# Token differences, vectors and the receptance projection of an RWKV-7 layer as one stage, worked in four token pieces with eight resident weight tiles

## Chip, core and metric

The kernel runs on one core of one Trainium2 chip (trn2). The metric is the device time of that core in microseconds (us), from the first instruction to the last, as the median of several runs.

## What is computed

Two layers of a decoder are run for 1024 prompt tokens and for 8 sequences of 4 new tokens. Layer 0 is attention and layer 1 is RWKV-7 time mixing, and each ends with a gated convolutional feed-forward part. All is float32. The change touches only the entrance of layer 1's mixer:

```python
xp_in = rms_norm(xp, norm_mix_pre[1])                    # h below, for prompt and samples
x_prev = jnp.concatenate([shift_prev[:, None, :].astype(h.dtype), h[:, :-1]], axis=1)
xx = x_prev - h
xr, xw, xk, xv, xa, xg = (h + xx * mix[j] for j in range(6))
r = xr @ w_r
k = xk @ w_k
v = xv @ w_v
```

`shift_prev` is zero for the prompt and `state_shift` for the samples; the last row of `h` is an output (`shift_p`, `shift_s`). The other projections (rank 64 and 160 for decay, gate and `a`, then `k`) and the recurrence come after.

## The kernel before

All activations lie transposed: 128 features on the partitions, `KD` = 8 tiles of features, and `T` = 1056 columns, 1024 prompt tokens and 32 sample tokens. One such array is [128, 8, 1056] float32, 4224 KB. At this point of the program `x` is the residual stream; it lies in the tensor that the profile calls h, and `h`, the normed stream, lies in the one that the profile calls oT. `x` is kept in four groups of 264 columns, each 256 prompt columns and 8 sample columns, while `h` has the prompt first (`GROUPS` = 4, `GP` = 256, `GW` = 264, `NS` = 32).

The program is a row of stages. A `Stage` opens tiles in SBUF and PSUM, gives each engine its own instruction list, and ends with a barrier of all engines: no engine starts on the next stage before the slowest has finished this one. Inside a stage each engine runs its list in order and semaphores order the engines among themselves. Loads are issued by SyncE (SP) and stores of whole arrays by ScalarE (ACT), so they are in two different DMA queues, and both are served by the same 16 DMA engines.

Four stages matter here.

- `stage_rwkv_vectors` ("vec"). SP loads 13 parameter vectors as rows (13 DMAs of 8 rows of 512 bytes), the shift state (8 rows of 4 KB) and the first weight tile of `w_r`. GpSimd fills `B` (spread_heads). VectorE makes `h` from `x`, gain and `K.rstd`, one feature tile at a time, and the differences `xx` one tile behind it. TensorE turns the rows, the state, `B` and the last tokens (`ends`) with transposes, and VectorE copies the results to `V` (the vectors), `E`, `prev` and `last_row`. SP stores the two parts of `last_row` and waits for them before the stage ends.
- `stage_linear` "rr", the receptance projection. ACT stores `x` to DRAM (`S.x`, s_x in the profile). VectorE mixes `m = h + xx * mix`, 24 operations of 352 columns. TensorE multiplies: output tile by output tile (8), three chunks of 352 columns (`NCH`, `CW`), eight feature tiles deep. Weight tiles alternate between two buffers. The first is `w0`, the tensor w_up_first, which the stage ahead has filled; the second is loaded by the stage itself. VectorE takes each result out of PSUM. When the seventh tile is done, SP loads the first weight tile of the next stage into `w0` (the `follow` argument).
- `stage_linear` "rv", the value projection, of the same form. Here ACT first stores `z`, the receptance (`S.r`, s_r in the profile), and its sample rows, which TensorE turns first. Its first weight tile is in `w0` already.
- `stage_lora` "lw", "lg" and "la" come next, with stores of one 4224 KB array at the start of each.

An output tile of a projection is 24 matmuls, each a [128, 128] weight against 352 columns. The profile shows each float32 matmul as two records, called halves below, so a tile is 48 halves.

Of the kernel before, what the change touches and what calls it, by code (L numbers as in the profile page):

```python
# [21 lines left out]
P = 128  # L22
# [2777 lines left out]
def stage_rwkv_vectors(nc, K, I, x, h, xx, V, E, B, prev, O, follow):  # L2800


    n_vec = len(VECTORS)
    with Stage(nc, "vec") as s:
# [4 lines left out]
        tp = s.ps("tp", [P, n_vec * KD])  # L2809
        tq = s.ps("tq", [P, KD, NB])  # L2810
        tr = s.ps("tr", [1 + NB, KD, P])
        te = s.ps("te", [P, KD, 16])
        made, spread, followed, scaled, shifted = (s.sem(n) for n in ("made", "spread", "followed", "scaled", "shifted"))
        loaded, turned, taken, picked, stored = (s.sem(x) for x in ("loaded", "turned", "taken", "picked", "stored"))
        block = s.block()
        src = [I.rk_mix[0][j] for j in range(6)] + [x[0] for x in (I.rk_w0, I.rk_a0, I.rk_k_k, I.rk_k_a)]
        src += [I.rk_r_k[0].rearrange("h n -> (h n)"), I.rk_ln_w[0], I.rk_ln_b[0]]

# [10 lines left out]
        def _(sp):  # L2829
# [3 lines left out]
            for dst_w, dram in follow:  # L2833
                sp.dma_start(dst_w, dram).then_inc(followed, 16)
# [3 lines left out]
            sp.wait_ge(taken, 4)  # L2838
# [4 lines left out]
            sp.wait_ge(followed, 16 * len(follow))  # L2843

        @block.tensor
        def _(pe):
            pe.wait_ge(made, 2)
# [3 lines left out]
            pe.wait_ge(loaded, 16 * (n_vec + 1))  # L2851
            pe.wait_ge(picked, 2)
            pe.transpose(tp[:, :], rows[:, :], K.ident[0:n_vec * KD, 0:n_vec * KD]).then_inc(turned, 1)
            for k in range(KD):
                last = pe.transpose(tq[:, k, :], state[:, k * P:(k + 1) * P], K.ident[0:NB, 0:NB])
            last.then_inc(turned, 1)
# [3 lines left out]

        @block.vector
        def _(dve):
            def shift(k):
                dve.wait_ge(scaled, 2 * k + 2)
                hs, xs = (t[:, k, SEQ:T].rearrange("p (b t) -> p b t", b=NB) for t in (h, xx))
                dve.tensor_tensor(xx[:, k, 1:SEQ], h[:, k, 0:SEQ - 1], h[:, k, 1:SEQ], ALU.subtract)
                dve.tensor_scalar(xx[:, k, 0:1], h[:, k, 0:1], -1.0, None, ALU.mult)
                dve.tensor_tensor(xs[:, :, 1:NQ], hs[:, :, 0:NQ - 1], hs[:, :, 1:NQ], ALU.subtract).then_inc(shifted, 1)

            for k in range(KD):  # L2870
# [4 lines left out]
                if k >= 1:  # L2875
                    shift(k - 1)
# [1212 lines left out]
```

## Time and profile before

| | |
|---|---|
| Median of 3 runs | 4913.31 us (4912.76 to 4915.94) |
| Profiled execution, span | 4914.5 us |
| TensorE busy | 4297.6 us, 87% |
| VectorE busy | 2830.5 us, 58% |
| ScalarE busy | 1090.6 us, 22% |
| All data moved by DMA | 463.30 MB, mean 94 GB/s |
| First instruction of the vector stage | 2638.13 us |
| First matmul of the receptance projection | 2668.43 us |
| First matmul of the value projection | 2787.27 us |

The profile is one execution; its span of 4914.5 us is 1.2 us over the median and inside the range of the runs. Times in the rows below are from the start of that span. A wait is of interest here only if it ends last before TensorE goes on, or before a barrier opens. The DMA share is the mean over 16 DMA engines, and a DMA's time to landing runs from its issue to its semaphore.

### The profile page before, as it was taken

How to read it: one execution, taken by the hardware profiler on the slowest of the kernel's cores; microseconds unless marked ns; L12 is line 12 of the kernel's file. 1: busy time of each engine (PE TensorE's matmuls, PEld its weight loads, DVE VectorE, ACT ScalarE, POOL GpSimd, SP SyncE). 2: the span in 40 equal slices, each digit the busy share in tenths (PEclk: the TensorE clock that was granted, in tenths of full speed). 3: DMA queues.
4: the chain of work that ended last, by engine and by line, in shares of the span. 5: the costliest groups of instructions: out<-in, count | busy, mean ns of one | idle time of the engine just before them, and what ended most of it. 6: DMA issues, size and time to landing. Idle time of an engine off the chain costs nothing. (4 is left out here: it accounts for less than half of the span.)

```text
span 4914.5 us, 82625 instructions
## 1 busy us (share of the span) xinstructions
PE 4297.6 (87%) x32966; PEld 3202.7 (65%) x32966; DVE 2830.5 (58%) x4027; ACT 1090.6 (22%) x2027; POOL 315.6 (6%) x443
## 2 busy tenths in 40 slices
PE   7998889877777989999996999688886879999998
PEld 5565335444434568887995655377784558888897
DVE  3798666289931455555445122479886355555454
ACT  1200555344431112222000011122222012222100
POOL 0000000400044000000000000022220000000000
PEclk9999999899978999999998999799997889999999
DMA  3012000299966011112442231422213211111343
GB/s 101 22 39 63 2 1 1 69 333 353 374 202 185 33 46 43 43 43 61 130 122 80 71 111 65 156 61 59 59 38 155 81 50 43 43 43 34 102 132 123
DMA packets 553336, 463.30 MB, mean 94 GB/s; under 512 B 77346, under 2 KB 472138, under 8 KB 548827
## 3 DMA queue, kind: packets, MB, share of 16 engines
q1 hardware_dynamic: 522210, 409.36, 26.5%
q10 hardware_dynamic: 21088, 32.80, 2.0%
q0 software_dynamic: 9728, 16.80, 1.2%
q8 instruction: 220, 3.60, 0.3%
q14 instruction: 90, 0.73, 0.0%
HBM read 397.01 MB, written 61.71 MB: 93 GB/s over the span
## 5 line engine op out<-in xcount | busy, mean ns | idle before, releaser
L346 PE MATMUL proj_acc<-hT,oT 128*128 128x352 f32 x864 | 258.7, 463 | 6.2 <-SPq L320 6.2
L346 PEld LDWEIGHTS proj_acc<-hT,oT 128*128 128x128 f32 x864 | 165.6, 192 | 99.7 <-SPq L320 7.1
L550 DVE TENSOR_SCALAR_CACHE_REDUCE oT<-scores,proj_cand 128x384 bf16<-128x384 f32 (+1 forms) x186 | 164.4, 943 | 1.1
L2285 ACT ACTIVATE fup_c<-fup_c 128x1072 f32<-128x1072 f32 x44 | 48.3, 1097 | 504.6 <-DVEq L2333 504.6
L3253 POOL TENSOR_TENSOR scan_om<-scan_low,scan_level 128x512 f32<-128x512 f32 x80 | 131.2, 1652 | 391.3 <-PE scan_u L3335 294.4
L1261 DVE MAX8 sstick_best<-vtok 32x8 f32<-32x4100 f32 x32 | 141.1, 4409 | 0.0
L1264 DVE MATCH_REPLACE8 vtok<-sstick_best,vtok 32x4100 f32<-32x4100 f32 x32 | 140.8, 4401 | 0.0
L2485 PE MATMUL fdown_acc<-hidden,h 128*128 128x176 f32 x792 | 124.7, 317 | 9.1 <-SPq L2459 9.1
L2485 PE MATMUL fdown_acc<-hidden,oT 128*128 128x176 f32 x792 | 124.1, 316 | 9.2 <-SPq L2459 9.2
L1174 ACT ACTIVATE sstick_kT<-sstick_tp 128x512 f32<-128x512 f32 x248 | 127.7, 597 | 2.2 <-PE sstick_tp L1067 1.8
L2485 PEld LDWEIGHTS fdown_acc<-hidden,h 128*128 128x128 f32 x792 | 121.6, 193 | 9.5 <-SPq L2459 9.5
L2485 PEld LDWEIGHTS fdown_acc<-hidden,oT 128*128 128x128 f32 x792 | 121.1, 193 | 9.8 <-SPq L2459 9.6
L2332 DVE SCALAR_TENSOR_TENSOR fup_c<-fup_u,taps,fup_c 128x1072 f32<-128x1072 f32 x88 | 117.4, 1334 | 13.5 <-DVE fup_c L2331 4.5
L2331 DVE SCALAR_TENSOR_TENSOR fup_c<-fup_u,taps,fup_c 128x1072 f32<-128x1072 f32 x88 | 117.5, 1335 | 12.2 <-DVE fup_c L2330 5.2
L2359 DVE TENSOR_TENSOR fup_u<-rstd,fup_acc_c 128x512 f32<-128x512 f32 x44 | 30.3, 688 | 162.3 <-PE fup_acc_c L2239 162.3
L1837 DVE SCALAR_TENSOR_TENSOR mixed<-xx,vectors,oT 128x352 f32<-128x352 f32 (+1 forms) x128 | 69.9, 625 | 69.6 <-PEq L95 69.6
L2282 ACT ACTIVATE fup_u<-fup_acc_a 128x512 f32<-128x512 f32 x44 | 26.3, 598 | 351.9 <-PE fup_acc_a L2239 351.9
L3335 PE MATMUL scan_u<-scan_Tm,scan_om 64*64 64x64 f32 x2560 | 95.0, 233 | 10.4 <-DVE scan_TT L3665 6.9
L2239 PE MATMUL fup_acc_a<-oT,w_up_first 128*128 128x264 f32 x352 | 85.0, 396 | 21.4 <-ACTq L2271 21.4
L2346 DVE TENSOR_TENSOR fup_u<-rstd,fup_acc_c 128x528 f32<-128x528 f32 x44 | 31.0, 705 | 124.8 <-PE fup_acc_c L2239 124.8
L2066 PE MATMUL ro_acc<-receptance,ro_w 128*128 128x352 f32 x336 | 102.8, 459 | 0.0
L2066 PE MATMUL aout_acc<-oT,aout_w 128*128 128x352 f32 x336 | 102.8, 459 | 0.0
(684 smaller groups left out, 9784.4 us busy)
## 6 DMA issues: line engine op xcount, KB each, us to landing
fup_w<-in_ffn_w_up SPq DMA_DIRECT2D x66, 512.0 KB, 5.0
oT<-in_ffn_w_down SPq DMA_DIRECT2D x48, 704.0 KB, 4.8
h<-in_ffn_w_down SPq DMA_DIRECT2D x48, 704.0 KB, 4.7
scores<-in_cache_sb_k SPq DMA_DIRECT2D x128, 256.0 KB, 6.0
qb<-in_cache_sb_k SPq DMA_DIRECT2D x128, 256.0 KB, 6.1
qi<-in_cache_sb_v SPq DMA_DIRECT2D x128, 256.0 KB, 6.0
ka<-in_cache_sb_v SPq DMA_DIRECT2D x128, 256.0 KB, 6.0
w_up_first<-in_ffn_w_up SPq DMA_DIRECT2D x22, 512.0 KB, 3.9
```

Of the source, the lines that this page charges most:

```text
L346: last = pe.matmul(acc[u][0:m, c, 0:CW], w[u][:, k, 0:m], hT[:, k, c * CW:(c + 1) * CW], start=(k == 0), stop=(k == KD - 1))
L550: self.mark(dve.tensor_scalar(self.junk[:, at:at + (CHOOSING[t] + 1) * P], score, at_least, 0.0, ALU.is_ge, ALU.add, accum_out=self.count[ ...
L1174: act.activation(kT[:, p % 2, :, i % 4, (i // 4) * P:(i // 4 + 1) * P], tp[t % 3][:, :].rearrange("p (f n) -> p f n", f=HP), ACT.Copy).the ...
L1261: link(dve.max(best[:, :], score))
L1264: link(dve.match_replace(score, best[:, :], score, LOW))
L2066: last = pe.matmul(acc[:, u % RING, 0:CW], w[n][:, k, :], src[:, k, cols(c)], start=k == 0, stop=k == KD - 1)
L2239: last = pe.matmul(acc[n][:, g, 0:GW], weights[:, k, :], moving[:, k, g * GW:(g + 1) * GW], start=begin and k == 0, stop=k == HK - 1, skip ...
L2331: link(dve.scalar_tensor_tensor(out=c, in0=ubuf[u][:, 1:1 + CO], scalar=tap[1], in1=c, op0=ALU.mult, op1=ALU.add))
L2332: link(dve.scalar_tensor_tensor(out=c, in0=ubuf[u][:, 2:2 + CO], scalar=tap[2], in1=c, op0=ALU.mult, op1=ALU.add))
L2485: last = pe.matmul(bank[n], weights[:, k, :], moving[:, k, :], start=begin and k == 0, stop=k == DOWN_K - 1, skip_group_check=True)
L3253: pool.tensor_tensor(om[:, heads(g), :], low2[:, heads(g), 0, :], level[:, l, :].unsqueeze(1).to_broadcast(full), ALU.mult).then_inc(om_re ...
L3335: last = pe.matmul(spot(h, c, False), om[half(c), h, :], Tm[half(c), h, :], start=True, stop=True, skip_group_check=True)
```

## The change

The stages "vec" and "rr" become one, `stage_receptance`. The 1056 columns are worked in four pieces of 256, 256, 256 and 288 columns. For each piece VectorE makes `h` (8 operations), the differences of all feature tiles (one operation of 8x256), and the mix (8 operations) into one of two piece buffers `m`; TensorE multiplies the piece with all eight output tiles; ACT takes the results out of four PSUM banks. All eight weight tiles of `w_r` stay in SBUF: one in `w0`, two in `ranks` (the space of the three LoRA weights), five in new tiles. The vectors are turned ahead of the multiplication, and ACT, no longer VectorE, takes them; the first mix waits for them (`vectors_taken`). The last tokens are turned behind the last matmul. The store of `x` to `S.x`, which stood at the start of "rr", is ACT's first instruction in the joint stage. The value projection gets no first weight tile any more (`None` in place of `w0`): it has two tiles of its own and loads both.

```diff
-def stage_rwkv_vectors(nc, K, I, x, h, xx, V, E, B, prev, O, follow):
+def stage_receptance(nc, K, I, x, h, xx, z, V, E, B, prev, O, w_r, spare_w, x_save):
...
+    PIECES = GROUPS
+    RING = 4
+    bounds = [(g * GP, (g + 1) * GP if g < GROUPS - 1 else T) for g in range(GROUPS)]
+    loads = column_loads(w_r, KD)
...
+        m = s.sb("m", [P, 2, KD, GP + NS])
+        w = spare_w + [s.sb(f"w{n}", [P, KD, P]) for n in range(KD - len(spare_w))]
+        acc = s.ps("acc", [P, RING, 512])
...
-            for dst_w, dram in follow:
-                sp.dma_start(dst_w, dram).then_inc(followed, 16)
+            for n in range(KD):
+                for dram, rs, ks in loads(n):
+                    sp.dma_start(w[n][rs, ks, :], dram).then_inc(w_loaded[n], 16)
...
+            pe.wait_ge(loaded, 16 * (n_vec + 1))
+            pe.transpose(tp, rows[:, :], K.ident[0:n_vec * KD, 0:n_vec * KD])
...
+            for p in range(PIECES):
+                a, b = bounds[p]
+                pe.wait_ge(mixed, p + 1)
+                for n in range(KD):
+                    u = p * KD + n
+                    if p == 0:
+                        pe.wait_ge(w_loaded[n], 16)
+                    if u >= RING:
+                        pe.wait_ge(evacuated, u - RING + 1)
+                    for k in range(KD):
+                        last = pe.matmul(acc[:, u % RING, 0:b - a], w[n][:, k, :], m[:, p % 2, k, 0:b - a], start=k == 0, stop=k == KD - 1)
+                    last.then_inc(product, 1)
...
+        @block.scalar
+        def _(act):
+            act.dma_start(x_save, x[:, :, :]).then_inc(kept, 16)
+            act.wait_ge(turned, 1)
+            act.activation(V[:, :, :].rearrange("p j k -> p (j k)"), tp, ACT.Copy)
+            act.activation(E[:, :, :], te, ACT.Copy)
+            act.activation(prev[:, :, :], tq, ACT.Copy).then_inc(vectors_taken, 1)
+            for p in range(PIECES):
+                a, b = bounds[p]
+                for n in range(KD):
+                    u = p * KD + n
+                    act.wait_ge(product, u + 1)
+                    act.activation(z[:, n, a:b], acc[:, u % RING, 0:b - a], ACT.Copy).then_inc(evacuated, 1)
+            act.wait_ge(turned, 2)
+            act.activation(last_row[:, :], tr[:, :, :].rearrange("p k n -> p (k n)"), ACT.Copy).then_inc(taken, 1)
+            act.wait_ge(kept, 16)
...
-            def shift(k):
-                dve.wait_ge(scaled, 2 * k + 2)
-                hs, xs = (t[:, k, SEQ:T].rearrange("p (b t) -> p b t", b=NB) for t in (h, xx))
-                dve.tensor_tensor(xx[:, k, 1:SEQ], h[:, k, 0:SEQ - 1], h[:, k, 1:SEQ], ALU.subtract)
-                dve.tensor_scalar(xx[:, k, 0:1], h[:, k, 0:1], -1.0, None, ALU.mult)
-                dve.tensor_tensor(xs[:, :, 1:NQ], hs[:, :, 0:NQ - 1], hs[:, :, 1:NQ], ALU.subtract).then_inc(shifted, 1)
-
-            for k in range(KD):
-                dve.scalar_tensor_tensor(out=h[:, k, 0:SEQ].rearrange("p (g n) -> p g n", g=GROUPS), in0=grouped(x[:, k, :])[:, :, 0:GP],
-                                         scalar=K.gain[:, k:k + 1], in1=grouped(K.rstd[:, :])[:, :, 0:GP], op0=ALU.mult, op1=ALU.mult).then_inc(scaled, 1)
-                dve.scalar_tensor_tensor(out=h[:, k, SEQ:T].rearrange("p (g n) -> p g n", g=GROUPS), in0=spread_groups(x[:, k, :]),
-                                         scalar=K.gain[:, k:k + 1], in1=spread_groups(K.rstd[:, :]), op0=ALU.mult, op1=ALU.mult).then_inc(scaled, 1)
-                if k >= 1:
-                    shift(k - 1)
-            dve.wait_ge(scaled, 2 * KD)
-            dve.tensor_copy(ends[:, :, 0:1], h[:, :, SEQ - 1:SEQ]).then_inc(picked, 1)
-            dve.tensor_copy(ends[:, :, 1:1 + NB].unsqueeze(3), h[:, :, SEQ:T].rearrange("p k (b t) -> p k b t", b=NB)[:, :, :, NQ - 1:NQ])\
-               .then_inc(picked, 1)
-            shift(KD - 1)
-            dve.wait_ge(turned, 4)
-            dve.tensor_copy(V[:, :, :].rearrange("p j k -> p (j k)"), tp[:, :]).then_inc(taken, 1)
-            dve.tensor_copy(E[:, :, :], te[:, :, :]).then_inc(taken, 1)
-            dve.tensor_copy(prev[:, :, :], tq[:, :, :]).then_inc(taken, 1)
-            dve.wait_ge(taken, 3)
-            hs, xs = (t[:, :, SEQ:T].rearrange("p k (b t) -> p k b t", b=NB)[:, :, :, 0:1] for t in (h, xx))
-            dve.tensor_tensor(xs, prev[:, :, :].unsqueeze(3), hs, ALU.subtract).then_inc(shifted, 1)
-            dve.tensor_copy(last_row[:, :], tr[:, :, :].rearrange("p k n -> p (k n)")).then_inc(taken, 1)
+            for p in range(PIECES):
+                a, b = bounds[p]
+                for k in range(KD):
+                    at = p * GW
+                    last = dve.scalar_tensor_tensor(out=h[:, k, a:a + GP], in0=x[:, k, at:at + GP], scalar=K.gain[:, k:k + 1],
+                                                    in1=K.rstd[:, at:at + GP], op0=ALU.mult, op1=ALU.mult)
+                    if p == PIECES - 1:
+                        last = dve.scalar_tensor_tensor(out=h[:, k, SEQ:T].rearrange("p (g n) -> p g n", g=GROUPS), in0=spread_groups(x[:, k, :]),
+                                                        scalar=K.gain[:, k:k + 1], in1=spread_groups(K.rstd[:, :]), op0=ALU.mult, op1=ALU.mult)
+                last.then_inc(scaled, 1)
+                dve.wait_ge(scaled, p + 1)
+                if p == 0:
+                    dve.tensor_scalar(xx[:, :, 0:1], h[:, :, 0:1], -1.0, None, ALU.mult)
+                lo = max(a, 1)
+                last = dve.tensor_tensor(xx[:, :, lo:a + GP], h[:, :, lo - 1:a + GP - 1], h[:, :, lo:a + GP], ALU.subtract)
+                if p == 0:
+                    dve.wait_ge(vectors_taken, 1)
+                if p == PIECES - 1:
+                    dve.tensor_copy(ends[:, :, 0:1], h[:, :, SEQ - 1:SEQ]).then_inc(picked, 1)
+                    dve.tensor_copy(ends[:, :, 1:1 + NB].unsqueeze(3), h[:, :, SEQ:T].rearrange("p k (b t) -> p k b t", b=NB)[:, :, :, NQ - 1:NQ])\
+                       .then_inc(picked, 1)
+                    for k in range(KD):
+                        hs, xs = (t[:, k, SEQ:T].rearrange("p (b t) -> p b t", b=NB) for t in (h, xx))
+                        dve.tensor_tensor(xs[:, :, 1:NQ], hs[:, :, 0:NQ - 1], hs[:, :, 1:NQ], ALU.subtract)
+                    hs, xs = (t[:, :, SEQ:T].rearrange("p k (b t) -> p k b t", b=NB)[:, :, :, 0:1] for t in (h, xx))
+                    last = dve.tensor_tensor(xs, prev[:, :, :].unsqueeze(3), hs, ALU.subtract)
+                last.then_inc(shifted, 1)
+                dve.wait_ge(shifted, p + 1)
+                if p >= 2:
+                    dve.wait_ge(product, KD * (p - 1))
+                for k in range(KD):
+                    last = dve.scalar_tensor_tensor(out=m[:, p % 2, k, 0:b - a], in0=xx[:, k, a:b], scalar=V[:, 0, k:k + 1], in1=h[:, k, a:b],
+                                                    op0=ALU.mult, op1=ALU.add)
+                last.then_inc(mixed, 1)
...
-            stage_rwkv_vectors(nc, K, I, x, h, xx, V, E, B, prev, O, first(I.rk_w_r[0]))
-            m, z = (c.enter_context(nc.sbuf_tensor(n, [P, KD, T], F32)) for n in ("mixed", "projected"))
+            z = c.enter_context(nc.sbuf_tensor("projected", [P, KD, T], F32))
+            spare_w = [w0] + [ranks[:, i * D:(i + 1) * D].rearrange("p (k n) -> p k n", k=KD) for i in range(2)]
+            stage_receptance(nc, K, I, x, h, xx, z, V, E, B, prev, O, I.rk_w_r[0], spare_w, S.x)
+            m = c.enter_context(nc.sbuf_tensor("mixed", [P, KD, T], F32))
...
-            stage_linear(nc, K, "rr", m, KD, column_loads(I.rk_w_r[0], KD), KD, z, lead(0, (x, S.x, None)), w0, first(I.rk_w_v[0]))
-            stage_linear(nc, K, "rv", m, KD, column_loads(I.rk_w_v[0], KD), KD, x, lead(3, (z, S.r, S.new["r"])), w0,
+            stage_linear(nc, K, "rv", m, KD, column_loads(I.rk_w_v[0], KD), KD, x, lead(3, (z, S.r, S.new["r"])), None,
```

SP's list, from the receptance weights to the start of the value projection. Before (rr_w and w_up_first are the two weight buffers; L1875 is the load for the stage after, L92 the end of a stage):

```order
L1871 DMA rr_w<-in_rk_w_r 128x8x128
L1867 REGISTER_ALU
L1867 COMPARE_AND_BRANCH
L1875 DMA w_up_first<-in_rk_w_v 128x8x128
L92 UNCONDITIONAL_BRANCH
L1859 UNCONDITIONAL_BRANCH
L1866 DMA rv_w<-in_rk_w_v 128x8x128
L1867 UNCONDITIONAL_BRANCH
L1867 ISA
L1871 ISA
L1871 DMA w_up_first<-in_rk_w_v 128x8x128
```

And now, from the shift state on, which stands right behind the 13 vectors:

```order
L2844 DMA vec_state<-in_state_shift 8x1024
L2847 DMA w_up_first<-in_rk_w_r 128x8x128
L2847 DMA ranks<-in_rk_w_r 128x8x128 x2
L2847 DMA vec_w<-in_rk_w_r 128x8x128 x5
L2850 DMA spread_heads<-spread_heads 16x1024 x2
L2852 DMA out_shift_p<-vec_last_row 1x1024
L2853 DMA out_shift_s<-vec_last_row 8x1024
L92 UNCONDITIONAL_BRANCH
L1859 UNCONDITIONAL_BRANCH
L1866 DMA rv_w<-in_rk_w_v 128x8x128 x2
L1867 UNCONDITIONAL_BRANCH
L1867 ISA
```

All eight receptance tiles are now asked for ahead of the first matmul. The load of the first value tile has gone from the end of the receptance stage to the head of the value stage, where L1866 now has two loads and the same wait behind them.

ACT's list, from the last instruction of layer 0's feed-forward part to the value projection. Before:

```order
L2556 ACTIVATE rstd<-fdown_power_new,eps 128x352
L92 UNCONDITIONAL_BRANCH
L1878 UNCONDITIONAL_BRANCH
L1809 DMA s_x<-h 128x8448
L92 UNCONDITIONAL_BRANCH
L1878 UNCONDITIONAL_BRANCH
L1809 DMA s_r<-projected 128x8448
L1812 DMA s_r_new<-rv_kept_rows 32x1024
```

And now (vec_small is the PSUM bank that holds the turned vectors, `E` and the state):

```order
L2884 UNCONDITIONAL_BRANCH
L2886 DMA s_x<-h 128x8448
L2888 ACTIVATE vectors<-vec_small 128x104
L2889 ACTIVATE pick_heads<-vec_small 128x128
L2890 ACTIVATE prev<-vec_small 128x64
L2896 ACTIVATE projected<-vec_acc 128x256 x24
L2896 ACTIVATE projected<-vec_acc 128x288 x8
L2898 ACTIVATE vec_last_row<-vec_tr 9x1024
L92 UNCONDITIONAL_BRANCH
L1878 UNCONDITIONAL_BRANCH
L1809 DMA s_r<-projected 128x8448
L1812 DMA s_r_new<-rv_kept_rows 32x1024
```

The 4224 KB store s_x has moved from the start of the receptance stage to the start of the vector work, so it now stands in time beside the 14 small loads. Three small copies, 32 evacuations and the copy of the last row are new on ACT. The store s_r of the value stage is where it was.

## Rows read from the trace of the kernel before

**Rows 1.** The page, its first line.

```profile
span 4914.5 us, 82625 instructions
```

**Rows 2.** Timeline, vector stage and start of receptance: start us, us, engine, line, operation.

```profile
2638.13 2.01 SPq L2831 DMA_DIRECT2D vec_rows<-in_rk_mix  x6
...
2642.69 0.29 SPq L2832 DMA_DIRECT2D vec_state<-in_state_shift  x1
...
2659.39 0.41 PE L2853 MATMUL vec_tp<-ident,vec_rows 104*128 104x104 f32 x1 [17.83 <-DVE vec_ends L2879]
...
2660.68 1.88 PE L2858 MATMUL vec_tr<-ident,vec_ends 128*9 128x128 f32 x8
...
2664.64 0.25 SPq L2839 DMA_DIRECT2D out_shift_p<-vec_last_row  x1
...
2667.56 0.41 ACTq L1809 DMA_DIRECT2D s_x<-h  x1
...
2667.69 11.99 DVE L1837 SCALAR_TENSOR_TENSOR mixed<-xx,vectors,oT 128x352 f32<-128x352 f32 x24 [3.08 <-PEq L95]
...
2668.43 16.39 PE L1894 MATMUL rr_acc<-mixed,w_up_first 128*128 128x352 f32 x48 [5.87 <-DVE mixed L1837]
...
2684.66 5.78 PE L1894 MATMUL rr_acc<-mixed,rr_w 128*128 128x352 f32 x19
```

**Rows 3.** Timeline, end of receptance and start of the value projection.

```profile
2769.86 14.36 PE L1894 MATMUL rr_acc<-mixed,rr_w 128*128 128x352 f32 x48
...
2786.37 0.41 ACTq L1809 DMA_DIRECT2D s_r<-projected  x1
...
2786.40 1.03 PE L1822 MATMUL rv_kept_tp<-ident,projected 128*32 128x128 f32 x8 [2.18 <-PEq L95]
...
2786.45 0.38 SPq L1866 DMA_DIRECT2D rv_w<-in_rk_w_v  x1
...
2787.27 14.39 PE L1894 MATMUL rv_acc<-mixed,w_up_first 128*128 128x352 f32 x48
...
2801.50 14.36 PE L1894 MATMUL rv_acc<-mixed,rv_w 128*128 128x352 f32 x48
```

**Rows 4.** DMA, 2667.9 to 2679: packets, MB, share by queue; issues, us to landing.

```profile
q10 hardware_dynamic: 128, 4.33, 97.8%
q1 hardware_dynamic: 112, 0.06, 1.7%
...
rr_w<-in_rk_w_r SPq DMA_DIRECT2D x1, 512.0 KB, 14.0
```

**Rows 5.** DMA issues, 2785 to 2788.

```profile
rv_w<-in_rk_w_v SPq DMA_DIRECT2D x1, 512.0 KB, 14.1
```

**Rows 6.** DMA issues, 2600 to 2830: KB each, median us to landing.

```profile
rr_w<-in_rk_w_r SPq DMA_DIRECT2D x4, 512.0 KB, 4.0
```

**Rows 7.** DMA issues, 2960 to 2985 (second LoRA stage of rank 64).

```profile
s_g<-h ACTq DMA_DIRECT2D x1, 4224.0 KB, 15.1
...
w_up_first<-in_rk_w_k SPq DMA_DIRECT2D x1, 512.0 KB, 15.6
```

**Rows 8.** Timeline, VectorE's mixes of 528 columns.

```profile
2903.25 10.96 DVE L1837 SCALAR_TENSOR_TENSOR mixed<-xx,vectors,oT 128x528 f32<-128x528 f32 x16 [0.78 <-PEq L95]
```

**Rows 9.** Timeline, TensorE, runs of 16 halves of 264 columns.

```profile
2265.36 3.72 PE L2239 MATMUL fup_acc_d<-h,oT 128*128 128x264 f32 x16
2268.92 3.72 PE L2239 MATMUL fup_acc_a<-h,fup_w 128*128 128x264 f32 x16
```

**Rows 10.** Groups by line and shape, ScalarE out of PSUM: busy us, mean ns.

```profile
L684 ACT ACTIVATE stick_expd<-stick_z 128x1024 f32<-128x1024 f32 x24 | 24.5, 1023 | 12.7 <-PE stick_z L627 12.6
...
L2283 ACT ACTIVATE fup_u<-fup_acc_a 128x16 f32<-128x16 f32 x44 | 7.9, 179 | 0.0
```

**Rows 11.** Windows: busy us by engine (instructions), PEclk, DMA share, GB/s.

```profile
2634.00:2638.00 4.00, 0.17 (x1) 0.00 (x0) 2.35 (x1) 0.55 (x1) 0.00 (x0) 1.00 0.00 0
...
2638.00:2642.00 4.00, 1.03 (x8) 0.93 (x8) 3.82 (x5) 0.00 (x0) 2.26 (x2) 0.53 0.04 11
```

## What the change will do to the time, predicted beforehand

> **What bounds the kernel now.** I read the timeline around the two stages that are joined, because the page's average over 4914.5 us [rows 1] says nothing about them. The vector stage starts with SP's first load at 2638.13, and the receptance projection's first matmul comes at 2668.43, 30.3 us later [rows 2]. In between TensorE does only transposes, and VectorE works almost through: it makes `h` and `xx` for all columns before one mix can start. From 2668.43 to 2769.86 + 14.36 = 2784.22 TensorE runs without a stall, so VectorE, SP and ACT are all hidden behind it. Then 2.15 us pass to the next stage's first instruction (2786.37), and 0.90 us more to its first matmul at 2787.27 [rows 3]. So TensorE sets the end, and the time of this part is the sum of three things: when the receptance stream can start, how long it is, and how soon the value stream can start behind it.
>
> The DMA rows are the second view. While the 4224 KB store s_x runs, its queue q10 moves 128 packets and 4.33 MB, and the SP queue q1 only 112 packets and 0.06 MB [rows 4]. Per DMA engine that is 8 packets of 33.8 KB against 7 of 512 bytes, so the two queues take turns packet by packet, and a load in small packets gets about 1.5% of the bytes. The 512 KB load rr_w, issued with the store, lands after 14.0 us [rows 4], rv_w beside s_r after 14.1 [rows 5]; the same load without a store beside it takes 4.0 [rows 6]. In the kernel before nobody notices: both are second tiles, which TensorE wants 16.23 and 14.23 us after the first matmul (2684.66 - 2668.43, 2801.50 - 2787.27) [rows 2, 3].
>
> **The change, part by part.** It takes out one stage boundary and most of VectorE's work ahead of the first matmul. It also puts two loads that TensorE waits for at once beside a 4224 KB store.
>
> *Start of the receptance stream.* By VectorE alone it would come early. A mix of 528 columns costs 10.96 / 16 = 0.685 us [rows 8], one of 352 costs 11.99 / 24 = 0.500 [rows 2], so one of 256 costs 0.40. Piece 0 is 8 scalings, one difference over 8 x 255 columns (about 2.2 us at the same 1.05 ns per column) and 8 mixes: 3.2 + 2.2 + 3.2 = 8.6 us. But the mixes need `V`, and `V` needs 14 small loads, which now share the engines with s_x from the stage's first moment. Each of the 13 vector loads has 8 rows, so I count 14 data packets and 14 semaphore packets for each of the engines that carry them, 28 against the 7 that pass while the store lasts. They therefore land behind the store, as rr_w did. That load has 65 packets per engine and lands after 14.0; 37 packets fewer at no more than 4.0 / 65 = 0.06 us each give 11.8 to 14.0, and I take 13.0, so 2651.1. The bounds are 2642.69 + 4.0 = 2646.7, if the store held nothing up, and 2638.13 + 15.1 = 2653.2, by the row where a store and what came with it took longest [rows 7]. Then: 17 transposes, 1.29 us for the first nine (2659.39 to 2660.68) [rows 2] and 1.03 for eight [rows 3]; three copies on ACT, which by 179 ns for 16 elements and 1023 for 1024 [rows 10] are 0.25 + 0.27 + 0.22 = 0.75; eight mixes, 3.2; and the handoffs, 0.1 and 0.24 (2668.43 - 2667.69 - 0.50). First matmul: 2651.1 + 0.1 + 2.3 + 0.75 + 3.2 + 0.25 = 2657.7, which is 10.7 us earlier. w_up_first stands right behind the small loads in SP's queue and lands a little after them; the other seven tiles are wanted one per 3.5 us, and 512 KB alone takes 4.0 with all its latency [rows 6], so piece 0 does not stall on weights. Pieces 1 to 3 cost VectorE about 9 us each, the last a few us more, against 128 x 0.2158 = 27.6 on TensorE: hidden. ACT's evacuations of 256 columns (about 0.4 us each) are hidden too.
>
> *Length of the stream.* A half of 352 columns costs 14.23 / 48 = 0.2965 us [rows 3], one of 264 costs (2268.92 - 2265.36) / 16 = 0.2225 [rows 9], so one of 256 costs 0.2158 and one of 288 costs 0.2427. 384 x 0.2158 + 128 x 0.2427 = 113.9 us against 8 x 14.23 = 113.8. More instructions, same columns: +0.1 us. Both streams start on the half clock, so that cancels.
>
> *End of the stage.* Before, 2.15 us. Now the eight transposes of the last tokens stand behind the last matmul (1.03 [rows 3]), then ACT copies 1024 columns (1.02 [rows 10]), then SP stores two rows and waits; from that store's issue to the next stage's first instruction took 2.92 us (2664.64 to 2667.56) [rows 2]. With 0.1 for handoffs that is 5.1: +2.95 us. In the kernel before all this lay under VectorE's work, and its cover is gone. The value stage starts 10.7 - 0.1 - 2.95 = 7.7 us earlier, at 2778.7.
>
> *Start of the value stream.* Before, 0.90 us after the stage's start. Now the first tile is asked for 0.08 us after s_r is issued, which is just what rv_w did, and that landed 14.1 us later [rows 5]. It is first in its queue and the tile behind it cannot slow it. First matmul 14.2 us after the stage's start: +13.3 us. The value mixes (12.0 us) are done by then, so nothing new waits behind. The second tile lands a few us later and is wanted 14 later.
>
> *The clock.* TensorE's last work of layer 0's feed-forward part ends just after 2634, where the granted clock is 1.00, and in 2638 to 2642 it is 0.53 [rows 11], the lower of the two levels (1.2 and 2.4 GHz). The first receptance tile on that level took 16.23 us, the first value tile, after a gap of only 3 us with transposes in it, 14.23 [rows 2, 3]. The new gap ahead of the value stream is 5 + 14 us with a microsecond of transposes in the middle, so its first tile pays 16.23 - 14.23 = +2.0 us.
>
> **Sum.** -10.7 + 0.1 + 2.95 + 13.3 + 2.0 = +7.7 us (rounded terms). The profiled execution would be 4922.2; it stood 1.2 us above the median of the runs shown, so on the median of 4913.3 the forecast is 4921.0, +0.16%. What a measurement of this kernel can tell from no change is about 0.2%, 9.8 us. So the forecast is "the same", on its slow side.
>
> The Trainium skill (DMA: Bandwidth & Descriptors, Queues, rings and completion order) says that a DMA's semaphore increment lands only after every earlier write of that engine, of all queues. By that rule the small loads are held at least as long as rr_w was, which speaks against the change; the trace agrees, with rr_w at 14.0 us, and shows no small load apart.
>
> **Rivals.**
>
> *The store's shadow is longer than I take it (slower).* In the second rank-64 stage s_g landed after 15.1 us and the 512 KB load beside it after 15.6 [rows 7]. With those, the vectors land 2.1 us later and the first value tile 1.5: +11.3 us, 4924.6. It decides as soon as the two terms are off by more than 2.1 us together. For it: the small loads and the two value tiles put more packets in SP's queue than rr_w did. Against: in [rows 7] two loads of 4 KB rows were part of the traffic, which is not so here.
>
> *The small loads are not held.* If they slip through, the stream starts at 2653.3 and the sum is +3.3, 4916.6. For it: each is tiny. Against: 14 stand in one queue, and only 7 packets per engine pass.
>
> *A turn holds many small packets.* If eleven passed at each turn, 65 packets would be through in six turns of about 1.4 us (8 store packets in 11 us), the first value tile would land near 9 us, and the vectors would not be held: 7.7 - 5 - 4.4 = -1.7, 4911.6. Against: 112 small to 128 large packets [rows 4] is one for one. The Trainium skill (same page and section) has this case: an engine drains a whole packet of typically 9 to 17 descriptors before it switches. By that rule the load needs 4 to 8 turns; the trace disagrees, with one packet of 512 bytes to one of the store.
>
> *The store holds up neither.* First value tile after 4.0, vectors at 2646.7: 7.7 - 10.1 - 4.4 = -6.8, 4906.5. Even this is not 0.2%. A gain that shows needs, beside it, a TensorE that keeps its clock over the gap. Against: [rows 4, 5].
>
> **How the numbers follow.** The forecast 0.62, of which 0.08 lies above +9.8 (my sizes are good to some 2 us together, and the margin is 2.1). Longer shadow 0.17, another loss that I do not see 0.04, small loads not held 0.08, many packets a turn 0.05, neither held 0.04. Slower: 0.08 + 0.17 + 0.04 = 0.29. Faster: most of the last case still falls under 9.8 us, 0.03. Same: 0.68. The range is 4913 to 4926: the forecast's own (4918 to 4924), the not-held case and most of the long shadow, 0.83 together; many packets a turn and neither held lie below it.
>
> **What the changed profile would show.** Right: a wait of VectorE's first mix on ACT's copy that ends near 2654; first receptance matmul near 2658; no wait of TensorE on a weight tile in piece 0; a first value tile that lands about 14 us after its issue, with TensorE idle until then and a granted clock of 0.50 behind it; the second rank-64 stage and all after it shifted by a constant of about 8 us. Wrong would be: small loads on hand by 2647, a first value tile in 4 to 9 us, a stream longer than 117 us (halves of 256 columns above 0.216, or a stall on ranks or vec_w tiles), or a full clock at the value stream's start.

## The result, and the profile after

The changed kernel took 4925.41 us (median of 16 runs, 4919.64 to 4931.69), the kernel before 4913.85 us in runs beside it (16 runs, 4907.71 to 4919.25). The ratio is 1.002, 95% interval [1.0014, 1.0027]: 6.9 to 13.3 us slower, near 10 (the two medians differ by 11.6). The forecast was +7.7 us, inside the interval, and the range of 4913 to 4926 us held the time near its upper end; the measured point lies on the edge between "the same" and "slower".

The page of the changed kernel, first lines, against [rows 1] and the table of before:

```profile
span 4924.1 us, 82838 instructions
## 1 busy us (share of the span) xinstructions
PE 4302.2 (87%) x33094; PEld 3232.0 (66%) x33094; DVE 2823.3 (57%) x4036; ACT 1106.1 (22%) x2063; POOL 317.1 (6%) x443
```

The span is 9.6 us longer, TensorE is busy 4.6 us more, and VectorE 7.2 us less. The part that changed is read from the timeline, here the joint stage's beginning (start us, us, engine, line, operation):

```profile
2640.48 4.64 SPq L2843 DMA_DIRECT2D vec_rows<-in_rk_mix  x6
...
2640.49 0.35 ACTq L2886 DMA_DIRECT2D s_x<-h  x1
...
2644.79 2.27 DVE L2917 TENSOR_TENSOR xx<-oT 128x2040 f32<-128x2040 f32 x1
...
2652.64 0.30 SPq L2844 DMA_DIRECT2D vec_state<-in_state_shift  x1
...
2655.43 0.44 PE L2860 MATMUL vec_small<-ident,vec_rows 104*128 104x104 f32 x1 [18.92 <-DMA vec_state<-in_state_shift]
...
2658.30 3.26 DVE L2934 SCALAR_TENSOR_TENSOR vec_m<-xx,vectors,oT 128x256 f32<-128x256 f32 x8 [11.23 <-ACT prev L2890]
...
2661.61 5.30 PE L2877 MATMUL vec_acc<-vec_m,w_up_first 128*128 128x256 f32 x16 [3.92 <-DVE vec_m L2934]
...
2666.74 7.07 PE L2877 MATMUL vec_acc<-vec_m,ranks 128*128 128x256 f32 x32
...
2673.65 17.43 PE L2877 MATMUL vec_acc<-vec_m,vec_w 128*128 128x256 f32 x80
```

It answers to [rows 2]. The stage itself starts 2.4 us later than in the profile before. I do not count that as the change's: over all profiles here this instant lies between 2635.7 and 2643.2, whatever the kernel. So I count from the stage's start. VectorE's difference for piece 0 is done 6.6 us in. The last small load is issued 12.2 us in, and TensorE turns the vectors only at 14.95. The first mix follows at 17.8, the first receptance matmul at 21.1 (30.3 before). TensorE does not stop on a weight tile after that: w_up_first, ranks and vec_w run through. The end of that stage and the start of the value stage, as in [rows 3]:

```profile
2764.60 12.77 PE L2877 MATMUL vec_acc<-vec_m,vec_w 128*128 128x288 f32 x52
...
2777.21 1.04 PE L2881 MATMUL vec_tr<-ident,vec_ends 128*9 128x128 f32 x8
...
2779.32 0.27 SPq L2852 DMA_DIRECT2D out_shift_p<-vec_last_row  x1
...
2782.51 1.04 SPq L1866 DMA_DIRECT2D rv_w<-in_rk_w_v  x2
2782.51 0.40 ACTq L1809 DMA_DIRECT2D s_r<-projected  x1
...
2782.55 1.87 PE L1822 MATMUL rv_kept_tp<-ident,projected 128*32 128x128 f32 x8 [4.30 <-PEq L95]
...
2796.95 53.31 PE L1894 MATMUL rv_acc<-mixed,rv_w 128*128 128x352 f32 x172 [12.53 <-DMA rv_w<-in_rk_w_v]
...
2813.72 1.26 DVE L1907 COPY h<-rv_acc 128x1056 f32 x1 [17.97 <-PE rv_acc L1894]
```

The last matmul ends at 2777.37, so the stream is 115.76 us long (115.79 before). Then 5.14 us pass to the next stage (2.15 before), and in that stage TensorE waits for its first weight tile until 2796.95, which is 14.44 us (0.90 before). The first tile is taken out of PSUM at 2813.72, 16.77 us after its first matmul; before, the same copy came 14.54 us behind (2801.81 - 2787.27). Put together: -9.17 - 0.03 + 2.99 + 13.54 + 2.23 = +9.56 us. The span grew by 9.6 too, but that match is in part luck: the stage started 2.35 us later, and what comes behind that first copy was 2.3 us shorter (2110.4 us against 2112.7), and these two cancel. In the other profiles below, the growth of the span is between 2.2 us less and 4.3 us more than the sum of the five terms.

### The profile page after: what moved, and what is told of

It reads as the page before. It is cut to its first block and busy times, and to the rows that moved or that the text cites. A ratio compares the mean times of both kernels' runs of the same rounds, so it can differ in the third digit from the quotient of the medians.

```text
span 4924.1 us, 82838 instructions
## 1 busy us (share of the span) xinstructions
PE 4302.2 (87%) x33094; PEld 3232.0 (66%) x33094; DVE 2823.3 (57%) x4036; ACT 1106.1 (22%) x2063; POOL 317.1 (6%) x443
## 5 line engine op out<-in xcount | busy, mean ns | idle before, releaser
L1837 DVE SCALAR_TENSOR_TENSOR mixed<-xx,vectors,oT 128x352 f32<-128x352 f32 (+1 forms) x104 | 57.9, 635 | 125.3 <-PEq L95 125.3
L1894 PE MATMUL rv_acc<-mixed,rv_w 128*128 128x352 f32 x384 | 116.0, 466 | 12.5 <-DMA rv_w<-in_rk_w_v 12.5
L2332 DVE SCALAR_TENSOR_TENSOR fup_c<-fup_u,taps,fup_c 128x1072 f32<-128x1072 f32 x88 | 117.4, 1334 | 13.5 <-DVE fup_c L2331 4.5
L2331 DVE SCALAR_TENSOR_TENSOR fup_c<-fup_u,taps,fup_c 128x1072 f32<-128x1072 f32 x88 | 117.4, 1335 | 12.2 <-DVE fup_c L2330 5.6
L2359 DVE TENSOR_TENSOR fup_u<-rstd,fup_acc_c 128x512 f32<-128x512 f32 x44 | 30.3, 689 | 162.3 <-PE fup_acc_c L2239 162.3
L1894 PEld LDWEIGHTS rv_acc<-mixed,rv_w 128*128 128x128 f32 x384 | 74.1, 193 | 54.4 <-issue 14.7
L2239 PE MATMUL fup_acc_a<-h,w_up_first 128*128 128x264 f32 x352 | 85.1, 397 | 21.6 <-ACTq L2271 21.6
```

Of the source, the lines that this page charges most:

```text
L1894: last = pe.matmul(acc[u][:, c, 0:CW], w[u][:, k, :], src[:, k, c * CW:(c + 1) * CW], start=(k == 0), stop=(k == kt - 1))
L2331: link(dve.scalar_tensor_tensor(out=c, in0=ubuf[u][:, 1:1 + CO], scalar=tap[1], in1=c, op0=ALU.mult, op1=ALU.add))
L2332: link(dve.scalar_tensor_tensor(out=c, in0=ubuf[u][:, 2:2 + CO], scalar=tap[2], in1=c, op0=ALU.mult, op1=ALU.add))
```

## Experiments

Three edits each take back one loss, two more join them, and four more ask why. All ratios are to the kernel before, run beside on the same chip. The stage's start is the issue of SP's first small load.

| Kernel | stage's start to first receptance matmul | stream | gap to value stage | to first value matmul | first tile to its copy | sum against before | ratio, 95% interval |
|---|---|---|---|---|---|---|---|
| before | 30.30 | 115.79 | 2.15 | 0.90 | 14.54 | 0 | |
| changed | 21.13 | 115.76 | 5.14 | 14.44 | 16.77 | +9.6 | 1.002 [1.0014, 1.0027] |
| b_value_no_first | 30.28 | 115.84 | 2.13 | 14.43 | 16.94 | +15.9 | 1.0039 [1.0025, 1.0053] |
| a_value_first | 21.09 | 115.73 | 5.15 | 1.70 | 16.22 | -3.8 | 0.999 [0.9981, 0.9999] |
| a_store_late | 12.53 | 116.72 | 5.13 | 14.43 | 17.26 | +2.4 | 1.0009 [1.0, 1.0018] |
| a_row_early | 21.12 | 116.78 | 1.42 | 14.42 | 16.57 | +6.6 | 1.0017 [1.0008, 1.0026] |
| a_value_and_row | 21.15 | 118.10 | 1.44 | 0.91 | 14.53 | -7.6 | 0.9981 [0.9972, 0.999] |
| a_all_three | 12.51 | 117.60 | 1.44 | 0.90 | 14.54 | -16.7 | 0.9966 [0.9952, 0.9979] |
| a_store_behind_tiles | 21.12 | 117.15 | 5.14 | 4.51 | 17.32 | +1.6 | 0.9998 [0.9989, 1.0007] |
| a_mix_one_load | 20.62 | 117.24 | 5.14 | 14.43 | 17.52 | +11.3 | 1.0023 [1.0014, 1.0032] |
| b_store_first | 30.28 | 116.00 | 2.12 | 0.91 | 14.53 | +0.2 | 1.0004 [0.9995, 1.0013] |

The columns are from each kernel's timeline, as worked above, in us; the sum adds the five differences. The sum is of one execution each and is not good to better than about 2 us: a_value_first and a_store_behind_tiles have the same joint stage but for one weight load, and their streams are 115.73 and 117.15 us long.

**The lost first tile alone (b_value_no_first).**

```diff
-            stage_linear(nc, K, "rr", m, KD, column_loads(I.rk_w_r[0], KD), KD, z, lead(0, (x, S.x, None)), w0, first(I.rk_w_v[0]))
+            stage_linear(nc, K, "rr", m, KD, column_loads(I.rk_w_r[0], KD), KD, z, lead(0, (x, S.x, None)), w0)
-            stage_linear(nc, K, "rv", m, KD, column_loads(I.rk_w_v[0], KD), KD, x, lead(3, (z, S.r, S.new["r"])), w0,
+            stage_linear(nc, K, "rv", m, KD, column_loads(I.rk_w_v[0], KD), KD, x, lead(3, (z, S.r, S.new["r"])), None,
```

> The kernel before, with one edit: the value projection gets no first weight tile and loads both tiles itself, beside the store of the receptance. If the store holds the load up (my account of the result), the first value tile lands about 14 us after its issue, TensorE idles 13.5 us more, and the first tile is worked on the half clock (2.2 us more): +15.7 us, ratio 1.0032. Rival: the tile is late only by its own latency of 4 us; then the loss is 3.3 us and at most 2.2 for the clock, ratio 1.0007 to 1.0011.

Measured 1.0039 [1.0025, 1.0053], and +15.9 us in the five terms of the profile. The loss is there without the joint stage, at the size of the store account; the rival's 1.0007 to 1.0011 is outside the interval.

**The first tile given back (a_value_first).**

```diff
+            sp.wait_ge(product, KD * (PIECES - 1) + 1)
+            for dst_w, dram in follow:
+                sp.dma_start(dst_w, dram).then_inc(followed, 16)
             sp.wait_ge(taken, 1)
...
```

The value stage is given `w0` again; that call is left out here.

> The changed kernel, with the first value tile loaded into w0 during the last receptance piece, once the first of its eight products has freed w0. The 13.5 us wait ahead of the value stream goes. If the granted clock still falls in the remaining gap of 6 us, 3.9 us faster than before (ratio 0.9992); if it holds, 6.1 us faster (0.9988). Rival: the loss lies in the joint stage itself (piece loop, small matmuls, contention with eight tiles); then the ratio stays near 1.002.

Measured 0.999 [0.9981, 0.9999]. That rules out the rival, but it lies between the two expected values and cannot tell them apart. The profile can: its five terms add up to -3.8 us, for an expected -3.9 with a fallen clock and -6.1 without, and the granted clock did fall, as shown under a_value_and_row. The span of this profile, 4915.0 us, is not shorter than before, because its stage starts 3.4 us later and the part behind the terms was 0.9 us longer.

**The first tile without its store (a_store_behind_tiles).**

```diff
         def _(act):
+            if name == "rv":
+                for u in range(per):
+                    act.wait_ge(w_loaded[u], 16 * n_loads)
             lead.store(act)
```

> The changed kernel, except that in the value stage ACT issues the store of the receptance only when both of that stage's first two weight tiles have landed. The stage keeps its two loads of its own. If the store is what holds the first tile, it lands 4 us after its issue and the first value matmul comes 4.4 us after the stage's start and not 14.4: 10 us under the changed kernel, ratio to before 0.9999 to 1.0000. Rival: it is the two loads in one queue, or a stage without a filled tile, that costs 14 us; then nothing changes, 1.002.

Measured 0.9998 [0.9989, 1.0007], which reaches the expected ratio and not the rival's 1.002. The value stage's start in the timeline:

```profile
2782.07 1.03 SPq L1866 DMA_DIRECT2D rv_w<-in_rk_w_v  x2
...
2786.58 38.77 PE L1897 MATMUL rv_acc<-mixed,rv_w 128*128 128x352 f32 x121 [2.60 <-DMA rv_w<-in_rk_w_v]
...
2788.03 0.35 ACTq L1809 DMA_DIRECT2D s_r<-projected  x1
```

The two loads are the same and stand in the same queue, but the first matmul comes 4.51 us after their issue and not 14.44. It is the store beside them that costs 10 us (9.93).

**The store of x behind piece 0 (a_store_late).**

```diff
-            act.dma_start(x_save, x[:, :, :]).then_inc(kept, 16)
...
                     act.activation(z[:, n, a:b], acc[:, u % RING, 0:b - a], ACT.Copy).then_inc(evacuated, 1)
+                if p == 0:
+                    act.dma_start(x_save, x[:, :, :]).then_inc(kept, 16)
```

> The changed kernel, with the store of x issued by ACT behind the evacuations of piece 0 and not first in the stage. If that store holds up the 14 small loads, they land near 7 us after the stage's start and not 14.8, the first receptance matmul comes 13.5 us after the start and not 21.1, and the time falls by 7.6 us against the changed kernel: ratio to before 1.0004. Rival: SP itself is slow in issuing these loads (1.2 us apiece in the changed kernel, 0.3 before) for a reason that is not the store; then the issue times, the start at 21 us and the ratio of 1.002 stay.

Measured 1.0009 [1.0, 1.0018], which reaches the expected 1.0004 and not the rival's 1.002. The joint stage's timeline:

```profile
2642.23 2.02 SPq L2843 DMA_DIRECT2D vec_rows<-in_rk_mix  x6
...
2646.66 0.30 SPq L2844 DMA_DIRECT2D vec_state<-in_state_shift  x1
...
2648.59 0.43 PE L2860 MATMUL vec_small<-ident,vec_rows 104*128 104x104 f32 x1 [10.33 <-DMA vec_state<-in_state_shift]
...
2654.76 6.25 PE L2877 MATMUL vec_acc<-vec_m,w_up_first 128*128 128x256 f32 x16 [3.92 <-DVE vec_m L2935]
```

SP issues its 14 small loads in 4.7 us again, the vectors are turned 6.4 us after the stage's start, and the stream starts at 12.5 us (13.5 expected) instead of 21.1. SP's slow issue is gone with the store, against the rival.

**What holds the small loads (a_mix_one_load).**

```diff
+            sp.dma_start(rows[0:6 * KD, :], I.rk_mix[0].rearrange("j (k p) -> (j k) p", p=P)).then_inc(loaded, 16)
-            for j, v in enumerate(src):
+            for j, v in enumerate(src[6:], 6):
...
```

> The changed kernel, with the six mix vectors fetched by one load of 48 rows of 512 bytes instead of six loads of 8 rows: 9 small loads and not 14, the same bytes, the store of x still first. This asks what holds the small loads. Packets (my step in the prediction): an engine still has about 20 small packets against 7 that pass beside the store, so the last load lands 13 to 15 us after the stage's start as now, the first receptance matmul stays at 21.1 us, ratio 1.002. Issue on SP (each small load keeps SP for one turn of the store, 1.2 us, as the changed kernel's trace suggests): five turns fewer, the last load is issued near 7 us and not 12.2 and lands near 10, the first matmul comes 16 to 17 us after the start, and the ratio falls by 0.0009, to about 1.001.

Measured 1.0023 [1.0014, 1.0032]. The timeline:

```profile
2640.60 0.35 SPq L2842 DMA_DIRECT2D vec_rows<-in_rk_mix  x1
...
2647.93 1.22 SPq L2845 DMA_DIRECT2D vec_state<-in_state_shift  x1
...
2655.04 0.44 PE L2861 MATMUL vec_small<-ident,vec_rows 104*128 104x104 f32 x1 [18.41 <-DMA vec_state<-in_state_shift]
...
2661.22 6.77 PE L2878 MATMUL vec_acc<-vec_m,w_up_first 128*128 128x256 f32 x16 [3.92 <-DVE vec_m L2935]
```

The last small load is issued 7.3 us after the stage's start and not 12.2, and still TensorE gets the vectors at 14.4 (14.95 in the changed kernel) and starts the stream at 20.6. The rival said 16 to 17 and is refuted.

What stands in the queue is held, then. Up to 2651.7, when all packets of the store but its 16 last small ones have started, this kernel's DMA view reads:

```profile
DMA packets 233, 4.36 MB, mean 389 GB/s; under 512 B 33, under 2 KB 105, under 8 KB 105
```

No packet lies between 2 and 8 KB, so none of the eight 4 KB rows of the shift state had started, though their load was issued from 2647.93 on. At the head of the queue it is otherwise: the load of 48 rows passed at once. From 2640.5 to 2642.5 there were 64 small packets, 48 of 512 bytes and 16 of under 512. So a load beside the store is not late by its kind, but by its place in the queue. In the changed kernel itself the two limits lie close together. SP issued its last two small loads (ln_b and the state) at 2652.17 and 2652.64, when the store's large packets had all started, and issuing them about 5 us earlier is worth 0.5 us.

**The same store where there is cover (b_store_first).**

```diff
+        @block.scalar
+        def _(act):
+            act.dma_start(x_save, x[:, :, :]).then_inc(kept, 16)
+            act.wait_ge(kept, 16)
...
```

The store is taken out of the receptance stage.

> The kernel before, with the store of x issued first in the vector stage and not in the receptance stage. The 14 small loads then land some 8 us later than before, as in the changed kernel, but TensorE turns them only 21 us after the stage's start, behind VectorE's work on all columns. If only the cover decides, the time stays: ratio 1.000, within 1 us. Rival: the store also slows VectorE or SP by contention in SBUF; then the first receptance matmul comes 1 to 5 us later, ratio 1.0002 to 1.001.

Measured 1.0004 [0.9995, 1.0013]. The interval holds both the expected 1.000 and most of the rival's range; the profile decides, with the first receptance matmul at 30.28 us (30.30 before). The vector stage's timeline:

```profile
2648.34 0.30 SPq L2839 DMA_DIRECT2D vec_state<-in_state_shift  x1
...
2656.97 0.41 PE L2860 MATMUL vec_tp<-ident,vec_rows 104*128 104x104 f32 x1 [17.83 <-DVE vec_ends L2886]
...
2666.00 16.61 PE L1894 MATMUL rr_acc<-mixed,w_up_first 128*128 128x352 f32 x48 [5.86 <-DVE mixed L1837]
```

This stage began at 2635.72. SP's last small load is as late as in the changed kernel, 12.6 us in, and the stream does not start later for it: TensorE turns the vectors at 21.25, behind VectorE, where it also did before.

**The last tokens early (a_row_early).**

```diff
+                if p == PIECES - 1:
+                    pe.wait_ge(picked, 2)
+                    for k in range(KD):
+                        last = pe.transpose(tr[:, k, :], ends[:, k, :], K.ident[:, :])
+                    last.then_inc(turned, 1)
                 pe.wait_ge(mixed, p + 1)
...
```

> The changed kernel, with the last tokens turned ahead of the last piece's matmuls, and their copy and store under those. From the last matmul to the next stage's first instruction about 1.3 us and not 5.1, while 1.04 us of transposes move into the stream: 2.8 us less than the changed kernel, ratio to before 1.0014. Rival: the 5.1 us are mostly the barrier, and nothing changes (1.002).

ACT's copy of the last row moves with it. Measured 1.0017 [1.0008, 1.0026]: the point fits 1.0014, and the interval reaches the rival too. The profile tells them apart: the gap is 1.42 us and not 5.14. The stream is 1.0 us longer, as the transposes in it ask for, but streams scatter by as much.

**The clock (a_value_and_row).** First tile and last tokens early, store of x left first.

> The changed kernel with the first value tile loaded early and the last tokens turned early, the store of x left first. This asks for the clock: the gap ahead of the value stream shrinks from 6 to 2.2 us. If the granted clock then holds, the first value tile takes 14.2 us and not 15.9 to 16.6, and the time is 8.9 us under that of the kernel before, ratio 0.9982. If the clock falls all the same, 6.7 us, 0.9986.

Measured 0.9981 [0.9972, 0.999], which holds both expected values. The windows tell them apart. Both kernels at the same place (us; busy us of PE, PEld, DVE, ACT and POOL with instructions; PEclk, DMA share, GB/s). First a_value_first, with a gap of 5.15 us:

```profile
2781.00:2785.00 4.00, 1.48 (x8) 1.08 (x9) 1.39 (x3) 0.00 (x0) 0.00 (x0) 0.60 0.37 144
2785.00:2789.00 4.00, 4.00 (x10) 2.42 (x9) 4.00 (x9) 0.00 (x0) 0.00 (x0) 0.55 0.96 412
```

And a_value_and_row, with one of 1.44:

```profile
2781.00:2785.00 4.00, 3.90 (x19) 2.75 (x20) 3.81 (x8) 0.00 (x0) 0.00 (x0) 1.00 0.96 410
2785.00:2789.00 4.00, 4.00 (x15) 2.62 (x14) 4.00 (x9) 0.00 (x0) 0.00 (x0) 1.00 0.96 412
```

In the first kernel TensorE's last transposes ended at about 2779.2, the granted clock fell just before 2782, and the first window holds its value stage's start at 2783.48. In the second the gap had ended at 2781.06. So the granted clock falls to its lower level in the first and stays at 1.00 in the second, where the first value tile takes 14.53 us again. The profile's terms have -7.6 us where I expected -8.9; the difference lies in the receptance stream, 1.3 us longer than in a_row_early.

**All three (a_all_three).**

> The changed kernel with all three repairs: first value tile loaded during the last piece, store of x behind piece 0, last tokens turned ahead of the last piece. By the sum of the terms measured so far the receptance stream starts 12.5 us after its stage (30.3 before), 1.04 us of transposes lie in it, 1.3 us pass from its last matmul to the next stage (2.15 before), 0.9 us more to the first value matmul, and the first value tile takes 14.2 us on the full clock: 17.5 us faster than before, ratio 0.9964. Rival: the gains overlap, because a load or store moved out of one place collides in another; then under 12 us, ratio above 0.9976.

Measured 0.9966 [0.9952, 0.9979], 4898.44 us against 4914.74 (5 runs): 16.3 us under the kernel before, and so under the changed one too. The interval's upper end, 0.9979, just reaches the rival's 0.9976, so the profile has to decide. The end of the stream and the value stage:

```profile
2753.70 19.56 PE L2887 MATMUL vec_acc<-vec_m,vec_w 128*128 128x288 f32 x80
...
2774.70 0.40 ACTq L1809 DMA_DIRECT2D s_r<-projected  x1
...
2775.60 14.39 PE L1894 MATMUL rv_acc<-mixed,w_up_first 128*128 128x352 f32 x48
...
2790.14 1.26 DVE L1907 COPY h<-rv_acc 128x1056 f32 x1 [2.21 <-PE rv_acc L1894]
```

Nothing waits between them but the barrier. The five terms add up to -16.7 us and the span is 14.8 us shorter, for an expected 17.5 and a rival of under 12, so the gains add and do not overlap. The first value tile takes 14.54 us only where both the tile and the last tokens are early; neither edit alone keeps the clock.

## Why the prediction came out as it did

**Start of the stream.** The mechanism held, and its size was off by 1.5 us: 21.1 us after the stage's start where I had 19.6. The step is "37 packets fewer ... I take 13.0". The vectors were there at 14.95, near my upper bound of 15.1. The count of packets itself held. From 2640.5 to 2651.5 in the changed kernel (queue, packets, MB, share of 16 engines):

```profile
q10 hardware_dynamic: 128, 4.33, 92.0%
q1 hardware_dynamic: 59, 0.02, 0.6%
```

Only 59 small packets pass beside 128 of the store, where rr_w got 112 [rows 4]. That need not be a smaller share on the engines that carry them. One turn of the store in the changed kernel, 2645.0 to 2646.2, and one in the kernel before, 2670.9 to 2672.1:

```profile
q10 hardware_dynamic: 16, 0.54, 104.7%
q1 hardware_dynamic: 8, 0.00, 0.8%
...
q10 hardware_dynamic: 16, 0.54, 104.3%
q1 hardware_dynamic: 16, 0.01, 2.2%
```

Each of the 16 engines starts one store packet. Beside them start 16 small packets of rr_w, which has 128 rows, but 8 of loads that have 8 rows. If those 8 lie on 8 engines (the view does not name engines), it is one for one there as before, and about 7 of the forecast's 28 pass while the store lasts (59 / 8), as the prediction counted. The very first load was through by 2642.2, with 8 packets of 512 bytes and 8 of under 512; it is the tail of the list that lands behind the store.

What the sum lacked lies at the end. The last load's eight 4 KB packets started between 2653.5 and 2653.7, 13.1 us after the stage's start, and there the forecast had the vectors already landed. TensorE's wait ended 1.8 us later. In a_store_late the same rows started between 2647.4 and 2648.0, and TensorE's wait ended at 2648.59, about a microsecond behind. The 13.0 was scaled from rr_w and has no term of its own for this; why it is longer behind the store, no run shows. a_mix_one_load puts what SP's paced issue adds at about 0.5 us. Everything behind the landing (transposes, copies, eight mixes) was 6.2 us against 6.6 forecast.

The prediction also reasons that, by the Trainium skill's rule on the order of semaphore increments, the small loads are held at least as long as rr_w. That does not follow, because the rule is about earlier writes only, and it does not fit the trace, where the first load's packets had all started 1.7 us after the stage's start. The vectors came late because TensorE waits for all 14 loads.

**Length of the stream.** 115.76 against 115.9, and no tile of `w_r` came late. That it fits to 0.1 us is partly luck: with nearly the same joint stage the stream was 117.15 us in a_store_behind_tiles. What varies is its start on the lower clock: the first 16 halves took 5.30 us in the changed kernel and 6.69 in that one.

**End of the stage.** 5.14 against 5.1; right. The transposes (1.04) and the copy (1.01) were as forecast. From the store's issue to the next stage took 3.19 us (2779.32 to 2782.51) where the forecast had 2.92, and the transposes began before the last matmul had ended, so two small errors cancel.

**Start of the value stream.** 14.44 against 14.2. a_store_behind_tiles shows the cause, and b_value_no_first that it costs this much by itself.

**The clock.** +2.23 against +2.0. The windows of the changed kernel across the wait for the first value tile:

```profile
2792.00:2796.00 4.00, 0.00 (x0) 0.00 (x0) 3.75 (x7) 0.00 (x0) 0.00 (x0) 0.50 0.93 341
2796.00:2800.00 4.00, 3.05 (x5) 1.85 (x6) 0.00 (x0) 0.00 (x0) 0.00 (x0) 0.50 0.61 168
2800.00:2804.00 4.00, 4.00 (x13) 2.53 (x12) 0.00 (x0) 0.00 (x0) 0.00 (x0) 0.83 0.00 0
```

The clock is 0.50 before and behind the first matmul and rises only within the last window, whose mean is 0.83; from 2804 on it is 1.00. I had put the fall down to the whole gap of 19 us; a_value_first shows that the 5.15 us between the stages, of which TensorE had no work for some 4, are already enough, while gaps of 2.15 us before and of 1.44 us in a_value_and_row left the clock at 1.00.

**The rivals.** "The store's shadow is longer than I take it" was nearest: it was to decide if its two terms were off by more than 2.1 us together. They were off by 1.8 (1.53 at the start of the stream, 0.24 at the first value tile), and the whole sum by 1.9 (+9.6 against +7.7). By the timed runs the kernel stands just there, at 1.002 with an interval on both sides. "The small loads are not held" and "the store holds up neither" fail on the vectors at 14.95 us, although the first load of the list did slip through. "A turn holds many small packets" fails on the turns above. The Trainium skill (DMA: Bandwidth & Descriptors, Queues, rings and completion order) says that a DMA engine drains a whole packet, typically of 9 to 17 descriptors, from one queue before it switches. If what the profile counts as packets are those descriptors, no run here shows that: a turn of 16 store packets let 16 packets of rr_w pass, or 8 of the small loads.

So the change did what it says, and brought 9.2 us by starting TensorE earlier. It would have been 17.8 with the store of `x` behind piece 0 (a_store_late starts the stream 8.6 us sooner). It lost 18.8 us behind the stream, because the first value tile and the last tokens had lost their cover. None of this belongs to pieces or resident tiles as such: a_all_three keeps both and has all of it back.

## What to carry to other kernels

Before moving a store of megabytes, list every small load that will be in flight with it and who waits for each. Here a DMA engine passed about one small packet for each store packet of 33.8 KB, so the first load got through and the end of a list of 14 landed behind the store. Such a store belongs behind the first loads that anyone waits for. When a stage is rebuilt, the tile that the old one fetched for its successor, and the bookkeeping that lay under its slow engine, are part of its cost. An idle gap of TensorE can be paid twice, once as time and once in the clock of what follows: here the one of 5.15 us was, at 1.7 us more, and those of 1.44 and 2.15 us were not.

## What the runs showed of the hardware

SP's issue of one small load took 0.3 us alone [rows 2] and 1.2 us beside the store. That is about the time of one store packet, 0.92 x 11 us x 16 / 128 = 1.27 us by the rows above. Shortening the list brought the last issue 5 us forward and the vectors 0.5. The cost of a start on the lower clock is not fixed: the first 16 halves of the receptance stream took 5.30 us in the changed kernel, 6.25 in a_store_late and 6.76 in a_value_and_row, on the same work, and this moves sums like the above by over a microsecond.
